# Order of the query tiles in a differential attention stage: alternately short and long

**Profile.** The page is one execution under the profiler, slowest core; times in us unless marked ns, Lnnn a source line. Parts: engine busy times, 40 slices in busy tenths (PEclk is TensorE's granted clock), DMA queues, the critical chain, the costliest instruction groups (busy, mean ns, idle before and its releaser), DMA issues. The chain is left out here.

```text
span 2111.3 us, 33686 instructions
## 1 busy us (share of the span) xinstructions
PE 1701.5 (81%) x10436; PEld 1474.3 (70%) x10437; DVE 1141.7 (54%) x2285; ACT 853.0 (40%) x1870; POOL 603.9 (29%) x880
## 2 busy tenths in 40 slices
PE   5999999898969946876299999979899699288830
PEld 4898888777858835775179887868788587277720
DVE  2124767464645566874361366657446444666826
ACT  2114676344431123664141185745344312155612
POOL 1044322332330004441423423135224100144413
PEclk9999999897979958999599999989789799599975
DMA  5121060201032247993942301020010423488759
GB/s 163 51 100 42 11 210 11 81 11 61 1 141 110 92 127 247 291 299 128 260 121 91 102 11 68 15 71 13 20 50 11 160 110 134 128 252 275 246 182 216
DMA packets 171828, 248.88 MB, mean 118 GB/s; under 512 B 12848, under 2 KB 127536, under 8 KB 171584
## 3 DMA queue, kind: packets, MB, share of 16 engines
q1 hardware_dynamic: 145776, 156.88, 22.9%
q0 software_dynamic: 12384, 45.09, 8.1%
q10 hardware_dynamic: 13536, 45.23, 5.8%
HBM read 178.81 MB, written 75.69 MB: 121 GB/s over the span
## 5 line engine op out<-in xcount | busy, mean ns | idle before, releaser
L916 PE MATMUL ps<-act_hi,cw_lo 128*128 128x346 f32 (+1 forms) x576 | 199.8, 347 | 0.0
L922 PE MATMUL ps<-act_hi,cw_hi 128*128 128x346 f32 (+1 forms) x576 | 192.6, 334 | 0.0
L919 PE MATMUL ps<-act_lo,cw_hi 128*128 128x346 f32 (+1 forms) x576 | 192.3, 334 | 0.0
L1474 DVE TENSOR_REDUCE df_stat<-ps 16x1 f32<-16x16 f32 (+8 forms) x144 | 100.7, 699 | 86.1 <-PE ps L1035 81.8
L1241 ACT ACTIVATE prob<-ps,df_stat 16x16 f32<-16x16 f32 (+8 forms) x144 | 100.1, 696 | 112.0 <-DVE df_stat L1478 111.7
L244 PE MATMUL ps<-qk 64*128 64x512 f32 (+15 forms) x1080 | 136.2, 362 | 3.9 <-issue 3.0
L236 PE MATMUL ps<-wo_hi,mix_lo 128*128 128x512 f32 x288 | 118.7, 412 | 16.8 <-DVE wo_lo L645 16.8
L236 PE MATMUL ps<-gu_hi,xt_lo 128*128 x416 | 122.9, 296 | 11.5 <-DVE xt_lo L2165 5.5
L236 PE MATMUL ps<-act_hi,w_lo 128*128 128x346 f32 (+1 forms) x384 | 125.5, 327 | 2.1 <-DVE qk L1292 2.1
L1064 PE MATMUL ps<-v_rows,a_t 128*128 128x64 f32 (+2 forms) x720 | 109.1, 293 | 20.2 <-issue 17.4
L238 PE MATMUL ps<-act_hi,w_hi 128*128 128x346 f32 (+1 forms) x384 | 123.4, 321 | 0.0
(11 more groups left out here) (265 smaller groups left out, 4478.9 us busy)
## 6 DMA issues: line engine op xcount, KB each, us to landing
y_slots<-y_out ACTq DMA_DIRECT2D x52, 512.0 KB, 3.5
e_raw<-in_w_gate_dram SPq DMA_DIRECT2D x32, 512.0 KB, 4.8
e_raw<-in_w_up_dram SPq DMA_DIRECT2D x32, 512.0 KB, 6.2
e_raw<-in_w_down_dram SPq DMA_DIRECT2D x32, 512.0 KB, 6.8
h_rows<-nrm SPq DMA_DIRECT2D x27, 512.0 KB, 3.4
c_raw<-in_w_in_dram SPq DMA_DIRECT2D x24, 512.0 KB, 4.1
h_scaled_rows<-h_scaled ACTq DMA_DIRECT2D x18, 512.0 KB, 2.6
acc<-h_scaled_rows SPq DMA_DIRECT2D x17, 512.0 KB, 7.9
```

The source lines that it names most:

```text
L916: pe.matmul(ps[:, bank, 0:c1 - c0], cw_lo[c % 2][:, k, :], act_hi[:, k, c0:c1], start=k == 0, stop=False)
L919: pe.matmul(ps[:, bank, 0:c1 - c0], cw_hi[c % 2][:, k, :], act_lo[:, k, c0:c1], start=False, stop=False)
L922: last = pe.matmul(ps[:, bank, 0:c1 - c0], cw_hi[c % 2][:, k, :], act_hi[:, k, c0:c1], start=False, stop=k == KD - 1)
L1474: link(dve.tensor_reduce(st[:, s:s + 1], ps[0:rows, 2 * s:2 * s + pieces, 0:w], mybir.AxisListType.XY, ALU.max))
```

**Timings so far.**

- time, median of 3 runs: 2114.74 us (2114.18 to 2114.85)
- the profiled execution: its time, its span: 2113.04 us, 2111.3 us
- TensorE busy (matmuls): 1701.5 us, 81%
- VectorE busy: 1141.7 us, 54%
- ScalarE busy: 853.0 us, 40%
- GpSimd busy: 603.9 us, 29%
- first exponential of the stage, layer 0: at 389.1 us
- last transposed tile copied out, layer 0: at 598.0 us
- reductions for the maxima (line 1474): 144, 100.7 us, 0.70 us in the median
- granted TensorE clock, whole span: 0.893

**Computes.**

```python
for i in range(nb):                       # blocks of 128 queries, causal: lk grows with i
    s1 = einsum('bhqd,bhkd->bhqk', q1[:, :, sl], k1[:, :, :lk]) * scale
    s2 = einsum('bhqd,bhkd->bhqk', q2[:, :, sl], k2[:, :, :lk]) * scale
    a = (softmax(where(m, s1, NEG_BIG)) - lam * softmax(where(m, s2, NEG_BIG)))
    outs.append(einsum('bhqk,bhkd->bhqd', a, v[:, :, :lk]))
out = rms_norm(concatenate(outs), norm_g) * (1.0 - lam_init)
```

**Patch.** The order of the tiles is now XT, 0, 7, 1, 6, 2, 5, 3, 4 for the first pair of heads and 4, 3, 5, 2, 6, 1, 7, 0, XT for the second. Before it was XT, 0, 1, ..., 7 and then 7, ..., 1, 0, XT. Nothing else is changed: the same instructions, the same buffers, the same fill of 12 convolution matmuls in each step. All four units of tile 7 stood one after another before; now they stand in two groups of two.

```diff
-DIFF_ROWS = [XT] + list(range(XT))
+DIFF_ROWS = [XT] + [i for k in range(XT // 2) for i in (k, XT - 1 - k)]
```

**Outcome.** The edit cost 0.70% of the run time.

| | before | after |
|---|---|---|
| time, median of 7 runs each | 2114.85 us | 2128.88 us (2124.82 to 2135.84) |
| ratio after / before, 95% interval | | 1.0070 (1.0043 to 1.0097) |
| the profiled execution: its time, its span | 2113.04 us, 2111.3 us | 2135.84 us, 2134.1 us |
| TensorE busy over the span | 1701.5 us | 1710.0 us |
| mean granted clock over the span | 0.893 | 0.889 |

The account below looks back on a forecast made before the run. The prediction took TensorE to bound the differential stage. It summed 14 us of waits plus 7 us of clock minus 8 us of hidden waits to about 13 us slower, 2128 us, range 2114 to 2142 us.

Parts of the forecast that it names:

- TensorE reaches the long tile's transposes before the difference: Second step of a long tile: TensorE waits some 1.5 us for VectorE's difference, about 0.5 us more a step later.
- 14 us of waits: Differential stage, tiles 6 and 5 of both head pairs, a little for tile 7: 7 us a layer, 14 us in all.
- The clock costs 3 to 12 us, because tile 7 now comes in two groups: Around tile 7: two falls and recoveries per layer, low clock 80 to 100 us instead of 71, costing 3 to 12 us.
- Part of the waits hides under slower matmuls, 8 us back: Differential stage: at half clock part of the waits hides under slower matmuls, taking 5 to 10 us back, summed as 8.
- If separated groups let the clock rise at once, about 2108 us: Behind tile-7 groups: low clock falls from 71 to some 35 us, about 18 us back; chance of over 0.2% faster 0.16.

**Why the prediction was right in its time and wrong in a step.**

**The main cause.** The alternation of tiles 1 to 6 made the kernel slower: with tile 7 left together and only the other tiles alternating it took 2131.2 us, 0.58% above the old kernel, and with tile 7 split off and nothing else changed it took 2114.2 us, 0.32% below it. One thing that the alternation does is to leave the transposes of a long tile waiting for the softmax difference on VectorE: these waits grew from 3.0 to 7.4 us. With the difference taken ahead of the next unit's maxima, in the changed order, the kernel took 2116.3 us, 0.06% below the old one, instead of 0.70% above. But the same edit makes the old order faster too, by 0.41%, so the waits for the difference, with the slower matmuls that come with them, account for about half of the 0.70%. The other half stays when no such wait is left, beside a lower granted clock around tile 7; why it is lower there is open and is taken up below.

**"TensorE reaches the long tile's transposes before the difference": right.** The prediction put the wait in the second step of a long tile at 1.5 us. In the first pair of heads the trace has 1.24 us at tile 6 in both layers, and 1.20 and 0.60 us at tile 5, with the short tile's product at 1.02 us where 0.5 was estimated; in the second pair it has 1.0 us at tile 6 and 0.4 us at tile 5. The difference stands behind two maxima of 1.1 us in VectorE's program order, although the exponentials that it needs were done before the scores of the step began. The Trainium skill, "DVE: scalar operands, raw-bit mode, write accounting and state across instructions", section 5, says that VectorE's queue is one in-order queue; by that, only an edit of the program's order brings the difference earlier, and the trace agrees: moved ahead of the maxima the difference starts at 441.66 us, 1.3 us before the scores of its step end, where it had started 2.9 us behind their end.

**"14 us of waits": too large.** Waits for the difference grew from 3.0 to 7.4 us over both layers, by 4.4 us. The old order already had 3.0 us of them, which the estimate left out; the waits at tiles 5 and 6 were 0.4 to 1.2 us and not 1.5 throughout; and the extra half a microsecond in each following step did not come. The estimate's own figures, four waits of 1.5 us and four of 0.5 us a layer, also give 8 us and not 7.

**"The clock costs 3 to 12 us, because tile 7 now comes in two groups": the step that failed.** There is a cost in clock, and in the traces it is larger than that of the waits: of the 15.9 us that the stage grew by, 12.8 us are the same matmuls busy for longer. The size around tile 7 was also met: about 90 us of low clock, where 80 to 100 were forecast and the old order had 71. (A quarter to a half of an extra 10 to 30 us is 2.5 to 15 us, not 3 to 12.) But the split of tile 7 does not bring it: with the split alone the low clock around tile 7 came to about 72 us, the kernel was faster, and the mean granted clock rose from 0.892 to 0.895. The alternation brings it, in two ways. Behind the first long wait for the difference in layer 0 the clock fell to 0.57 over the 8 us from 447 to 455 us; between the tile-7 groups the changed kernel had 8.6 us of longer matmul time, about 6.4 us of it by the granted clock, beside 7.9 us of idle time, and both were gone once the difference came first. The larger part of the added low clock, about 19 of some 31 us, lies around tile 7. It did not go with the waits: with the difference first it came to about 95 us there. The Trainium skill, "TensorE: Matmul & The Clock Gate", section "A second HAM failure mode: psum-queue depth-cycling", describes a kernel whose short but frequent idle moments made the clock swing between its two levels. The trace agrees in part: in layer 0 the clock fell behind a wait of 1.24 us, in layer 1 it stayed at 2.4 GHz behind a wait of the same length.

**"Part of the waits hides under slower matmuls, 8 us back": not supported.** The prediction took 8 us off because part of the waits would pass while the matmuls run at half clock; no row showed such hiding, and no run shows it. That the total of 2128 us met the measured 2128.9 us is in part luck: too much for waits, a subtraction without a row behind it, and a clock term given to the wrong cause happen to add up to the right time.

**"If separated groups let the clock rise at once, about 2108 us": there is a gain, but not by this way.** Tile 7 split off alone gains 3.8 us against the kernel before. In the changed kernel the alternation outweighed that gain. But the low clock around tile 7 did not fall to 35 us: it was about 72 us with the split alone, against 71 before, so where the gain comes from is not shown.

**What stays open.** With the difference first in both orders, the new one is still 0.35% slower, with no wait for the difference in either and a mean granted clock of 0.887 against 0.892. The low clock then lies around the tile-7 groups. In the six windows of the second group with the second pair alternating it took 44.3, 51.3, 51.5, 51.5, 48.5 and 49.3 us; in the four with that pair in the old rise and fall 44.3, 43.2, 42.9 and 48.5 us. That points at the order just ahead of the group, where tile 6 stands two tiles before tile 7, but does not show it: the first six windows hold 16 to 18 more matmuls (in two of equal granted clock 40.32 against 38.49 us busy), each list has one window that looks like the other, and no run kept the alternation and moved tile 6 alone away. Nor does it explain the alternation in the first pair alone, which cost as much (1.0047 against 1.0039) with only 3.9 us more at that group, nor the kernel with tile 7 together, where tile 6 is far from tile 7 and the waits for the difference came to 10.2 us. The part of the cost that goes with the waits is itself known only roughly, at 7 us with 1 to 18 us possible.

**What to carry to other kernels.**

In a software pipeline, neighbouring work items of like size fill each other's waits: a long item's result has a long item's work in front of it. If short and long alternate, look for each step in which a long item waits and only a short one fills, and then compare the other engine's order of instructions with when its inputs are ready; here moving the difference ahead of the two maxima took the changed kernel back to the old kernel's time (0.06% below it). That step is worth taking in either order: it gained 0.41% in the old one too. And look at the granted clock after a short wait of TensorE, not only at the wait's own length: between the tile-7 groups 7.9 us of idle time came with 8.6 us of longer matmul time, about 6.4 us of it by the clock.

**What the runs showed of the hardware that was not expected.**

A wait of TensorE of 1.24 us was followed by a fall of its granted clock from 2.4 to 1.2 GHz for about 7 us (0.57 over 8 us) in layer 0 of the changed kernel, and likewise in both layers of the kernel with alternation in the first pair of heads (0.66 over 10 us). In layer 1 of the changed kernel the same wait, before the same transposes, left the clock at 1.00 over the next 8 us. Waits of 0.34 to 0.43 us in the old order left it at 1.00. So a wait of this length can cost a fall and need not, and one trace does not price it. And the same tile-7 group, with the same instructions, took 44.3 us in one layer and 51.3 us in the other of one execution, at a granted clock of 0.81 and 0.67.
